# Gate and up of a SwiGLU block: four products accumulated in one PSUM bank, partial sums copied by ScalarE

### What is the reference?

```
def swiglu(h, w_gate, w_up, w_down):
    return (jax.nn.silu(h @ w_gate) * (h @ w_up)) @ w_down

xp = xp + swiglu(rmsnorm(xp, norm2_g[l]), w_gate[l], w_up[l], w_down[l])
```

### Which lines change?

The order of the seven products becomes b11, t1, t2, b21, t3, b22, t4. b11, t2, t3 and t4 go to one bank and only b11 opens the accumulation, so the bank holds p1, then u2, u3 and c21, one behind the other. t1, b21 and b22 have a bank of their own each; an item has four banks, and two items alternate. ScalarE copies the bank out after b11 (p1), after t2 (u2) and after t3 (u3), and reads t4's result directly for the silu of a gate item; in an up item VectorE multiplies it straight from PSUM. TensorE waits, before t2, t3 and t4, for the copy of the same item. VectorE's sums for u2, u3 and c21 are left out. Two tiles of partial sums are placed elsewhere: p1 has one tile instead of two.

In the last item of a chunk ScalarE's high halves of the token parts are spread between its copies instead of standing behind them, and VectorE's first low half goes ahead of the combinations. The parts come in another order: S4 is now written over A11 and is needed by b22, and GpSimd may write it once the first low half is made.

```diff
-ORDER = ("b11", "t2", "t3", "t1", "b21", "t4", "b22")
-SLOT = {"t2": 0, "t3": 1, "t1": 2, "t4": 3}
+ORDER = ("b11", "t1", "t2", "b21", "t3", "b22", "t4")
+BANK = {"b11": 0, "t2": 0, "t3": 0, "t4": 0, "t1": 1, "b21": 2, "b22": 3}
+ADDS = {"t2": "b11", "t3": "t2", "t4": "t3"}
+SLOT = {"t1": 0, "t2": 1, "t3": 2, "t4": 3}
...
-        source_of = (A11, S2, S3, S1, A12, A22, S2)
+        source_of = (A11, S1, S2, A12, S3, A11, A22)
...
             def product_bank(g, name):
-                return ps[:, (M * g + ORDER.index(name)) % 8, :]
+                return ps[:, 4 * (g % 2) + BANK[name], :]
...
-                    eng.wait_ge(s.h_lo, M * sc + 1)
-                    eng.tensor_tensor(x[S2], x[A12], x[S2], ALU.subtract).then_inc(s.s_step, 1)
+                    eng.wait_ge(s.h_lo, M * sc)
+                    eng.tensor_tensor(x[A11], x[A12], x[S2], ALU.subtract).then_inc(s.s_step, 1)
...
+                def gated(g, which, ready):
+                    act.wait_ge(ready, g + 1)
+                    act.activation(sil[:, which, 0:width(g)], sil[:, which, 0:width(g)], ACT.Silu).then_inc(s.silu, 1)
...
                     act.wait_ge(s.done, done(g, "b11"))
-                    if g >= 2:
-                        act.wait_ge(s.c11, g - 1)
-                    act.activation(first[:, b, 0:n], product(g, "b11"), ACT.Copy).then_inc(s.p1, 1)
+                    if g >= 1:
+                        act.wait_ge(s.c11, g)
+                    act.activation(p1[:, 0:n], product(g, "b11"), ACT.Copy).then_inc(s.p1, 1)
+                    if turn:
+                        tokens_hi(turn, 0)
                     if g + 1 < N:
                         combos_hi(g + 1)
+                    act.wait_ge(s.done, done(g, "t2"))
+                    if g == 0:
+                        act.wait_ge(s.t_lo, 2)
+                    if g == 1:
+                        act.wait_ge(c.last_h, LAST_STORES)
+                    if g >= 2:
+                        act.wait_ge(s.c12, g - 1)
+                    act.activation(u2[b][:, 0:n], product(g, "t2"), ACT.Copy).then_inc(s.u2, 1)
+                    if turn:
+                        for m in (1, 2):
+                            tokens_hi(turn, m)
+                    act.wait_ge(s.done, done(g, "t3"))
+                    if g >= 1:
+                        act.wait_ge(s.c22, g)
+                    act.activation(u3[:, 0:n], product(g, "t3"), ACT.Copy).then_inc(s.u3, 1)
+                    if turn:
+                        for m in range(3, M):
+                            tokens_hi(turn, m)
...
-                    act.wait_ge(s.c12, g + 1)
-                    act.activation(sil[:, 2, 0:n], sil[:, 2, 0:n], ACT.Silu).then_inc(s.silu, 1)
+                    gated(g, 0, s.c11)
+                    gated(g, 3, s.c22)
+                    gated(g, 2, s.c12)
+                    act.wait_ge(s.done, done(g, "t4"))
+                    act.activation(sil[:, 1, 0:n], product(g, "t4"), ACT.Silu).then_inc(s.silu, 1)
...
+                def last_quarter(g):
+
+                    n, q = width(g), g // 2
+                    dve.wait_ge(s.done, done(g, "t4"))
+                    dve.wait_ge(s.silu, 4 * q + 4)
+                    dve.tensor_tensor(out_of(g)[:, 1, 0:n], product(g, "t4"), sil[:, 1, 0:n], ALU.mult).then_inc(s.quarter, 1)
...
-                    dve.tensor_tensor(u2[:, b, 0:n], product(g, "t2"), first[:, b, 0:n], ALU.add).then_inc(s.u2, 1)
...
+                    dve.wait_ge(s.u2, g + 1)
+                    dve.wait_ge(s.done, done(g, "t1"))
+                    dve.tensor_tensor(u2[b][:, 0:n], u2[b][:, 0:n], product(g, "t1"), ALU.add).then_inc(s.u4, 1)
...
-                    dve.tensor_tensor(u3[:, 0:n], u2[:, b, 0:n], product(g, "t3"), ALU.add).then_inc(s.u3, 1)
...
-                        if m >= 1:
-                            pe.wait_ge((s.p1, s.u2, s.u3, s.u4, s.c11, s.c21)[m - 1], g)
+                        if name in ADDS:
+                            pe.wait_ge({"t2": s.p1, "t3": s.u2, "t4": s.u3}[name], g + 1)
+                        elif g >= 2 and name == "b11":
+                            pe.wait_ge(*((s.quarter, 2 * g - 4 + 2) if is_up(g) else (s.silu, 2 * g)))
+                        elif g >= 2:
+                            pe.wait_ge({"t1": s.c22, "b21": s.c11, "b22": s.c12}[name], g - 1)
...
-                            pe.matmul(acc, a_hi, h_hi[:, d, :], start=d == 0, stop=False)
+                            pe.matmul(acc, a_hi, h_hi[:, d, :], start=d == 0 and name not in ADDS, stop=False, skip_group_check=name in ADDS)
```

More of the change, by code:

```diff
@@ L2398, in gate_up @@
         ps = psum("ps_gate_up", [P, 8, BLK])
-        source_of = (A11, S2, S3, S1, A12, A22, S2)
-        names = ("w_in0 w_in1 t_step t_made t_hi t_lo b_hi b_lo d_lo a11_in h_in s_step h_hi h_lo b_first done p1 u2 u3 u4 c22 c11 c21 c12 silu "
-                 "quarter summed act stored sum_stored s_stored ahead t2_hi t2_lo tail_in tail_var tail_rooted root_out root_in tail_turned tail_step tail_out")
+        source_of = (A11, S1, S2, A12, S3, A11, A22)
+        names = ("w_in0 w_in1 t_step t_made t_hi t_lo b_hi b_lo d_lo a11_in h_in s_step h_hi h_lo b_first done p1 u2 u3 u4 c22 c11 c12 silu "
+                 "quarter summed act stored sum_stored s_stored ahead t1_hi t1_lo tail_in tail_var tail_rooted root_out root_in tail_turned tail_step tail_out")
         with stage(nc, names) as (block, s):
@@ L2621, in tokens_hi @@
                     n = WIDTHS[sc]
-                    if sc and m == 6:
-                        act.wait_ge(s.s_step, 4 * sc)
-                    elif sc and m == 0:
+                    name = ORDER[m]
+                    if sc and name == "b11":
                         act.wait_ge(s.a11_in, 16 * sc)
-                    elif sc and m in (4, 5):
+                    elif sc and name in ("b21", "t4"):
                         act.wait_ge(s.h_in, 48 * sc)
                     elif sc:
-                        act.wait_ge(s.s_step, 4 * sc - 4 + {1: 2, 2: 3, 3: 1}[m])
+                        act.wait_ge(s.s_step, 4 * sc - 4 + {"t1": 1, "t2": 2, "t3": 3, "b22": 4}[name])
                     if sc >= 1:
@@ L2641, in _ @@
                     n, b = width(g), g % 2
+                    turn = g // ITEMS + 1 if g % ITEMS == ITEMS - 1 and g // ITEMS + 1 < SC else 0
                     if g + 1 < N:
@@ L2650, in _ @@
+                    act.wait_ge(s.done, done(g, "t3"))
[3 more added lines that the diff above has]
+                    if turn:
+                        for m in range(3, M):
+                            tokens_hi(turn, m)
                     if is_up(g):
-                        if g % ITEMS == ITEMS - 1 and g // ITEMS + 1 < SC:
-                            for m in range(M):
-                                tokens_hi(g // ITEMS + 1, m)
@@ L2709, in act_sums @@
                     one, two, five = [sums_of(g)[:, k, 0:n] for k in range(3)]
-                    dve.wait_ge(s.quarter, 4 * q + {0: 2, 1: 3, 2: 4}[which])
+                    dve.wait_ge(s.quarter, 4 * q + {0: 2, 2: 3, 1: 4}[which])
                     if which == 0:
@@ L2734, in _ @@
                 combos_lo(0)
-                for m in (2, 3):
-                    tokens_lo(0, m)
+                tokens_lo(0, 2)
                 base_lo(0)
-                for m in range(4, M):
+                for m in range(3, M):
                     tokens_lo(0, m)
@@ L2764, in _ @@
                             dve.wait_ge(s.s_stored, 16 * (q - (SC - 1) * PAIRS))
-                    quarter(g, "t1", u3[:, 0:n], 3, s.c22)
-                    dve.tensor_tensor(u2[:, b, 0:n], u2[:, b, 0:n], product(g, "t1"), ALU.add).then_inc(s.u4, 1)
-                    if turn:
-                        tokens_lo(turn, 1)
-                    if not is_up(g):
-                        dve.wait_ge(s.sum_stored, stored_before(q))
-                    quarter(g, "b21", first[:, b, 0:n], 0, s.c11)
+                    else:
+                        dve.wait_ge(s.sum_stored, stored_before(q))
+                    if g == 0:
+                        dve.wait_ge(s.t_lo, 2)
+                    dve.wait_ge(s.p1, g + 1)
+                    quarter(g, "b21", p1[:, 0:n], 0, s.c11)
+                    if turn:
+                        tokens_lo(turn, 2)
+                    dve.wait_ge(s.u3, g + 1)
+                    quarter(g, "t1", u3[:, 0:n], 3, s.c22)
                     if is_up(g):
@@ L2785, in _ @@
                     if turn:
-                        for m in range(4, M):
+                        tokens_lo(turn, 4)
+                    if is_up(g):
+                        last_quarter(g)
+                        act_sums(g, 1)
+                    if turn:
+                        for m in range(5, M):
                             tokens_lo(turn, m)
@@ L2806, in _ @@
                             pe.wait_ge(s.d_lo, 1)
-                        if g == 1 and name == "t2":
+                        if g == 1 and name == "t1":
```

68 lines of the change are left out of this document (25 added, 43 removed).

### What did one profiled run look like?

How to read it: one execution, slowest core, us unless ns; L and a number is a source line. 1 busy time by engine, 2 the same in 40 slices (tenths; PEclk the granted TensorE clock), 3 DMA queues, 4 the chain that set the end, 5 groups by cost and what they waited for, 6 DMA issues and landing times. The chain is left out here.

```text
span 2721.9 us, 42328 instructions
## 1 busy us (share of the span) xinstructions
PE 2609.9 (96%) x14706; PEld 2358.5 (87%) x14706; DVE 1878.3 (69%) x2513; ACT 1196.8 (44%) x2106; POOL 1726.6 (63%) x1004
## 2 busy tenths in 40 slices
PE   8999999989999998899989999999999998999998
PEld 7999898877787777787789998999999997888887
DVE  5366687488888888632387888787887784455564
ACT  4222321377777778744453334333433332232343
POOL 3387687489999999665656776677656660222232
PEclk9999999999999999999999999999999999999999
DMA  6588898666667677775636343534345536755564
GB/s 207 176 257 253 265 293 290 180 181 183 177 179 192 184 181 181 237 259 184 200 106 174 115 132 114 173 115 132 114 124 149 154 106 200 245 171 178 182 228 139
DMA packets 471718, 497.17 MB, mean 183 GB/s; under 512 B 173179, under 2 KB 360566, under 8 KB 470474
## 3 DMA queue, kind: packets, MB, share of 16 engines
q1 hardware_dynamic: 450722, 468.96, 57.4%
q10 hardware_dynamic: 20496, 24.45, 2.6%
q0 software_dynamic: 288, 1.05, 0.1%
HBM read 397.06 MB, written 94.16 MB: 180 GB/s over the span
## 5 line engine op out<-in xcount | busy, mean ns | idle before, releaser
L2826 PE MATMUL ps_gate_up<-h_hi,w_hi 128*128 128x344 f32 (+1 forms) x1584 | 509.0, 321 | 15.4 <-DVE h_lo L2692 14.6
L2827 PE MATMUL ps_gate_up<-h_lo,w_hi 128*128 128x344 f32 (+1 forms) x1584 | 507.2, 320 | 0.0
L2828 PE MATMUL ps_gate_up<-h_hi,w_lo 128*128 128x344 f32 (+1 forms) x1584 | 506.6, 320 | 0.0
L2826 PEld LDWEIGHTS ps_gate_up<-h_hi,w_hi 128*128 128x128 f32 x1584 | 299.1, 189 | 18.3 <-DVE h_lo L2692 16.5
L2828 PEld LDWEIGHTS ps_gate_up<-h_hi,w_lo 128*128 128x128 f32 x1584 | 299.4, 189 | 0.0
L2827 PEld LDWEIGHTS ps_gate_up<-h_lo,w_hi 128*128 128x128 f32 x1584 | 299.1, 189 | 0.0
L881 PE MATMUL ps_proj<-w_hi,h_lo 128*128 128x428 f32 (+1 forms) x800 | 284.6, 356 | 0.0
L1601 DVE TENSOR_TENSOR split_halves<-ps_turned,split_halves 128x512 fp32r<-128x512 f32 (+1 forms) x352 | 210.7, 614 | 65.3 <-ACT split_halves L1485 62.9
L3020 POOL TENSOR_TENSOR stock<-common 128x512 f32<-128x512 f32 x55 | 84.0, 1537 | 264.7 <-DMA common<-in_w_down 264.6
L2551 POOL TENSOR_TENSOR stock<-common 128x512 f32<-128x512 f32 x64 | 103.4, 1616 | 230.5 <-DVE w_lo L2677 230.5
L3222 PE MATMUL ps_down<-wd_hi,split_halves 128*128 128x512 f32 x616 | 241.1, 391 | 7.3 <-DVE wd_lo L3130 7.2
(11 more groups left out here) (407 smaller groups left out, 7280.0 us busy)
## 6 DMA issues: line engine op xcount, KB each, us to landing
stock<-in_cache_k SPq DMA_DIRECT2D x192, 256.0 KB, 3.5
common<-in_cache_v SPq DMA_DIRECT2D x172, 256.0 KB, 3.1
stock<-act_combined SPq DMA_DIRECT2D x56, 704.0 KB, 4.3
common<-in_w_gate SPq DMA_DIRECT2D x33, 1024.0 KB, 5.3
common<-in_w_up SPq DMA_DIRECT2D x33, 1024.0 KB, 6.8
common<-in_w_down SPq DMA_DIRECT2D x44, 512.0 KB, 5.9
page_v<-in_cache_v SPq DMA_DIRECT2D x84, 256.0 KB, 3.0
common<-in_w_in SPq DMA_DIRECT2D x44, 428.0 KB, 4.7
```

Source lines behind the costliest of these rows:

```text
L2826: pe.matmul(acc, a_hi, h_hi[:, d, :], start=d == 0, stop=False)
L2827: pe.matmul(acc, a_hi, h_lo[:, d, :], start=False, stop=False)
L2828: mm = pe.matmul(acc, a_lo, h_hi[:, d, :], start=False, stop=d == H - 1)
```

### How long did it take before?

| | |
|---|---|
| device time, median of three runs | 2722.22 us |
| span of the profiled execution | 2721.9 us |
| TensorE busy | 2609.9 us (96%) |
| weight loads busy | 2358.5 us (87%) |
| VectorE busy | 1878.3 us (69%) |
| GpSimd busy | 1726.6 us (63%) |
| ScalarE busy | 1196.8 us (44%) |

### What happened to the run time?

The kernel needs nearly the same time, 0.21% more.

The changed kernel takes 2726.6 us (median of 22 runs, 2722.2 to 2732.2) beside 2722.4 us for the kernel before (22 runs, 2714.4 to 2729.1). The ratio on record is 1.0021, with a 95% interval from 1.0014 to 1.0028: slower by 0.21%, or 5.7 us (3.8 to 7.6). It is not the quotient of the two medians, which are 4.2 us apart (0.15%, inside the interval); the ratios of the experiments are given in the same way. The profiled execution of the changed kernel took 2730.4 us, with a span of 2728.7.

What follows compares the result with a forecast made beforehand. TensorE, busy for 96% of the span, was taken as the bound. +8.3 (item 0) - 1.2 (turns) + 3.1 (item 7) - 1.5 (weight waits) - 0.5 (end) = +8.2 us on 2722.2, so 2730.4 us; range 2723 to 2742.

Steps and rivals of the forecast that it cites:

- Ordinary items: Items of the gate and up stage outside the special places: still 13.2 us each, nothing gained.
- The rival of a bubble in every pair: Each gate item and the next: p1 late by 0.3 us in 33 pairs, +10 us, 2740 us; chance 0.20.
- Item 0: First item of the stage: t2 waits for p1's copy, t3 for u2's; +8.3 us, bounds +7.8 and +12.9.
- Weight waits and the end: TensorE's waits for low halves of weight blocks go, -1.5 us; one VectorE operation fewer after the last item, -0.5 us.
- Item 7: t2 of item 7 waits for p1, held up by the store issued in item 6; +3.1 us, bounds 0 and +4.
- The turns: Items 22 and 44, first of a new token chunk: p1 late behind s4, t2 waits 8.0 us; -0.8 and -0.4 us.
- The third rival, turns repaired: Items 22 and 44: p1 hardly late, each loses 3 us, -15.4 us in place of -1.2, 2716 us; chance 0.10.
- the first rival: Gate items and the next: p1 ready at 14.5 to 16.3 us, due at 17.0, a bubble if missed; 2740 us, chance 0.20.

Runs made afterwards that it cites:

- e2: The changed kernel, with GpSimd making token combination s4 ahead of the weight combinations in items 21 and 43; 2725.6 us, ratio 1.0014.
- e6_slack_4: The changed kernel, with the three base copies ahead of p1 of each up item cut in four pieces each; 2735.9 us in one execution.
- e5_s4_first_no_sums: The changed kernel, with s4 ahead of the weight combinations and VectorE's sums and differences of quarters left out in items 21 and 43; 2723.1 us in one execution.

### Why was the prediction right, and where it was not?

**Ordinary items.** Said: 13.2 us, nothing gained. They took 13.18 before and after. The rival of a bubble in every pair had 0.20 for a slack that might be 0.6 us at the short end. p1 of item 15 was ready 15.8 us into item 14 (said: 14.5 to 16.3), the slack is about 1.2 us, and the rival is out.

**Item 0: right, for a slightly other reason.** Said: t2 at 1378.7, item 1 at 1390.7 plus 0.5 for the clock, +8.3; it was 1378.48, 1390.60, +8.0, in a stage that began 0.3 us earlier. The 0.5 was put on the last three products, which ran at the full clock; the low clock lay in t2 and b21, and was covered by the wait for u2, as the prediction had it for t2.

**Weight waits and the end: right.** -1.8 for -1.5, in items 2 and 10, and -0.4 for -0.5. With L2687 no wait of TensorE is left.

**Item 7: the mechanism right, the term twice too large.** Said +3.1, found +1.6. From c11's start to t2 it was 1475.38 - 1471.19 = 4.19 us, as worked out (4.2). The step that failed is the 1465.67 of the earlier trace rows, which was taken over from the old times: 15.5 us into item 6, where the changed kernel has 1471.19 - 1456.92 = 14.3. The store's own delay did not change (1465.67 - 1456.95 = 8.72 us from its issue to VectorE's release, 1471.19 - 1462.44 = 8.75 after), but it was issued earlier, at 5.5 instead of 6.8 us into the item. The store follows VectorE's last sum. The row below is this sum before the change, ended at 6.8 us into item 6; after the change it ended at 5.5 (1461.90 + 0.52, above).

```profile
1456.40 0.52 DVE L2720 TENSOR_TENSOR lead<-lead 128x344 f32<-128x344 f32 x1
```

That VectorE comes to it sooner because three sums are gone from its queue is read from the two timelines, not shown by a run. I counted the relief of VectorE as worth nothing outside TensorE's waits, and it moved a transfer that a wait hung on. Besides, the term was not added up right: 1469.9 less 1467.1 is 2.8 us, 2.9 with a hand-over, not 3.1.

**The turns: right in size, incomplete in cause.** Said: s4 ends at 20.6 us, p1 at 25.0, wait 8.0, a loss of 10.1. Found: 20.29, 24.72, 7.74, and a loss of 22.78 - 13.18 = 9.6 us, and 9.9 at the second. So -1.25 and -0.7 for -0.8 and -0.4, 0.7 us together. In the first turn 0.1 of the 0.5 is the delay of t2 and 0.4 the clock: t2 itself cost 1.7 us more, as put in, and the product behind it ran at the full clock, where 0.4 was put in (by the earlier trace rows it would have been 0.65: 3.16 us from start to start, less 0.62 of idle and 1.89). In the second turn that product did cost 0.4, and the 0.2 are the delay of t2. What fell is the sentence that the token parts are ready by 25 us or shortly behind, and that p1 has taken the place of the token waits. The last two were ready at 30.4 and 31.9 us, and the late p1 has only covered them. With p1 in time (e2) the waits for the token halves come back, 3.5 us the longest, and the item is nearly as long as in the kernel after. The trace of before had this in it: VectorE was busy for 23.82 of 24.10 us in that window, which is the mark of a limit, and I read it only as what ScalarE's queue waited for. The third rival, turns repaired and 2716 us, was weighed by when s4 ends. In e2 s4 ended at 11.5 us, under the 14 that I named as the point from which it decides, and the turns were not repaired. Its condition was not enough: VectorE's queue alone holds the turn at 21.0 us or more.

**The sum.** The five misses are -0.3, -1.5, -0.7, -0.3 and +0.1, with -0.2 in other items: +5.3 us where +8.2 were forecast. All but one go the same way. The forecast of 8.2 us stood on the edge of 0.3%, and I had put 0.52 on slower by more than that and 0.43 on no change; the result, 5.7 us (3.8 to 7.6), lies on the side that had the smaller share. One bound was also added up wrongly: in the first rival 14.5 and 1.6 us make 16.1, not 16.3, and the slack at the short end 0.8 us, not 0.6.

### What carries over to other kernels?

Read every queue that will stand ahead of a new wait, at the start of the stage and at each change of data: a wait with 1.2 us of slack in 62 ordinary items cost 9.6 and 9.9 us in two special ones. In a stretch where one engine is late, look whether another is busy from end to end, since then it may be a limit of its own: its last results, read from the same trace, say how much can be won by moving the late one earlier, and a move that sets GpSimd beside its operations can take that back. And a relief that buys nothing on its engine still moves what that engine releases, stores among them; take their issue times anew before pricing a wait on them.

### What did the runs show of the hardware?

- VectorE's operations on two SBUF operands can take several times their own length beside GpSimd. The 128x512 difference beside s4 took 3.66 us (L2706, e2_s4_first) and takes 0.68 elsewhere; a sum of 344 columns took 3.28 us (L2739, above) and 0.52 in a free stretch; and s4 itself took 5.08 us there for 3.35 in the kernel after. The 198 VectorE operations of the stage that read PSUM with 344 columns all took 0.50 to 0.52 us. This is the rule of the Trainium skill (SBUF — State Buffer, Who interferes with whom), by which a VectorE operation with one SBUF input does not contend with GpSimd, and one with two contends with a GpSimd operation that reads SBUF; the trace agrees on both halves. In e2_s4_first each seems to have waited for the other in turn: s4 began at 1655.19, while the weight difference ran at its free length of 2.28 us until 1657.25, and ended 3.0 us after that; the base difference, due at 1657.17, ended 0.56 us behind s4. GpSimd's busy time in the stage went from 581.3 to 577.4 us, 0.06 us per item, so the three sums removed had hardly held it up, as the prediction took it.
- What a wait costs beyond itself, from product to product (1.89 us at the full 2.4 GHz). Behind 7.74 us of idle (item 22, after) the first product took 3.57 us, at a granted clock of 0.50 (1.2 GHz), and the next 1.88 at 1.00; behind 6.32 us (item 0, after) 3.58 and 2.88; behind 3.99 us (item 7 of e6_slack_4) 3.61 and 2.43; behind 3.46 us (b21 in e2_s4_first) 3.58; behind 3.05 us (b21 in e5_s4_first_no_sums) 3.11 and 2.31. Behind 1.33 us (item 7, after) it took 2.00 and the granted clock of the item stayed at 1.00. So in these rows the waits of 3.0 us and more cost another 1.6 to 2.7 us, and the one of 1.3 us cost 0.1.
- Copying a partial sum out of a bank while TensorE fills another, and adding to that bank afterwards, cost nothing by itself: an ordinary item was 13.18 us with three such copies and without.
